# An mLSTM encoder block on eight cores: norm weights spread by TensorE, convolution diagonals by chunk, c turned by TensorE

**Trace summary.** One profiled execution on the slowest core, in us unless ns is written; L12 is line 12 of the kernel. 1 busy time (PEld: TensorE's weight loads), 2 busy tenths in 40 slices (PEclk: granted clock), 3 DMA queues, 4 the chain that ended last, 5 costly groups with the idle time before them and its releaser, 6 DMA issues.

```text
span 848.3 us, 16020 instructions; the slowest of 8 cores (830.4 to 848.3 us)
## 1 busy us (share of the span) xinstructions
PE 685.2 (81%) x5128; PEld 420.4 (50%) x5128; DVE 426.5 (50%) x895; ACT 370.7 (44%) x670; POOL 207.1 (24%) x302
## 2 busy tenths in 40 slices
PE   0299868989988687677755788999999999999665
PEld 0146434556544344344433574666666666666532
DVE  2352324433447667746556272556565556555444
ACT  2253434565644736536524352333334444434321
POOL 4410202131200000001011041333333333333243
PEclk9999999999999989999997899999999999999978
DMA  8561756394995893565999983555545454555301
GB/s 203 83 137 32 140 160 123 91 162 105 182 220 171 212 218 113 168 193 133 214 188 168 181 170 92 142 123 140 141 124 139 125 142 129 145 128 138 120 26 74
DMA packets 97633, 120.79 MB, mean 142 GB/s; under 512 B 48320, under 2 KB 66496, under 8 KB 96528
## 3 DMA queue, kind: packets, MB, share of 16 engines
q1 hardware_dynamic: 87280, 106.89, 48.8%
q0 software_dynamic: 10272, 12.89, 12.4%
HBM read 83.18 MB, written 39.08 MB: 144 GB/s over the span
## 4 chain that ended last, share of the span: by engine, by line
PE 57%; DVE 13%; issue 11%; ACT 6%; DMA 5%; POOL 3%; SPq 3%; DVEq 1%; ACTq 0%; POOLq 0%
PE ps_mm L1499 12%; PE ps_mm L1287 10%; PE ps_mm L1456 8%; PE ps_mm L1444 5%; PE ps_mm L1303 5%; DVE sb_cs L1165 3%; PE ps_pd L1408 3%; DMA sb_w_out<-w_out 2%; DVE sb_xn L1034 2%; PE ps_bb L1395 2%; DVE sb_vaf L1108 2%; ACT sb_hn L997 2%; SPq L514 2%; DMA SR_s<-sb_sr 1%; PE ps_bb L1392 1%
## 5 line engine op out<-in xcount | busy, mean ns | idle before, releaser
L1287 PE MATMUL ps_mm<-sb_ut,sb_w_mx 128*128 128x512 bf16 (+1 forms) x512 | 130.4, 405 | 11.5 <-DMA sb_ut<-sb_xn 5.8
L1165 DVE SCALAR_TENSOR_TENSOR sb_cs<-sb_cs,sb_gd,ps_pd 128x514 f32<-128x514 f32 x112 | 83.9, 749 | 31.3 <-PE ps_pd L1408 25.7
L945 ACT ACTIVATE sb_cb<-sb_cs,sb_gd 128x514 bf16<-128x514 f32 x120 | 85.6, 721 | 10.5 <-DVE sb_cs L1165 10.3
L1287 PEld LDWEIGHTS ps_mm<-sb_ut,sb_w_mx 128*128 128x128 bf16 x512 | 51.0, 104 | 73.0 <-issue 28.2
L887 ACT ACTIVATE sb_mxt<-ps_mm 128x512 bf16<-128x512 f32 (+1 forms) x64 | 37.8, 595 | 104.4 <-PE ps_mm L1287 104.3
L1303 PE MATMUL ps_mm<-sb_mxt,sb_cd 128*128 128x512 bf16 x320 | 79.4, 378 | 2.1 <-ACT sb_ctb L901 1.1
L1034 DVE SCALAR_TENSOR_TENSOR sb_xn<-sb_xt,sb_ssr,sb_g_in 128x1024 bf16<-128x1024 f32 x32 | 44.7, 1397 | 60.0 <-POOL sb_ssr L702 59.9
L963 ACT ACTIVATE sb_px<-ps_mm 128x512 bf16<-128x512 f32 x34 | 20.3, 596 | 110.2 <-PE ps_mm L1444 110.2
L803 POOL TENSOR_TENSOR sb_tt<-sb_tt,sb_c 128x1024 f32<-128x1024 f32 x15 | 31.9, 2126 | 144.4 <-DVE sb_tt L1205 144.4
L1499 PE MATMUL ps_mm<-sb_w_out,sb_ypt 128*128 128x512 bf16 x256 | 63.1, 391 | 4.0 <-DMA sb_w_out<-w_out 4.0
L1499 PE MATMUL ps_mm<-sb_w_out,sb_ym 128*128 128x512 bf16 x256 | 61.8, 385 | 1.6 <-POOL sb_ym L811 1.6
(11 more groups left out here) (160 smaller groups left out, 1223.1 us busy)
## 6 DMA issues: line engine op xcount, KB each, us to landing
sb_xt<-xl SPq DMA_DIRECT2D x32, 512.0 KB, 4.7
sb_oo<-xl SPq DMA_DIRECT2D x16, 512.0 KB, 8.3
out<-sb_oo SPq DMA_DIRECT2D x16, 512.0 KB, 3.6
HF_s<-sb_hf SPq DMA_DIRECT2D x14, 512.0 KB, 5.2
sb_hf<-HF_s SPq DMA_DIRECT2D x14, 512.0 KB, 8.5
VAR_s<-sb_var SPq DMA_DIRECT2D x16, 257.0 KB, 3.9
UT_s<-sb_ut SPq DMA_DIRECT2D x8, 512.0 KB, 5.1
C_s<-sb_ctb SPq DMA_DIRECT2D x4, 1024.0 KB, 7.4
```

The costliest lines, as they stand in the source:

```text
L945: e.activation(out=k.CB[T % 2][h][:, :, :], in_=k.CS[h][:, :, :], func=AF.Copy, scale=k.GD[:, T - 16, 4 * d + h:4 * d + h + 1]).then_inc(s ...
L1165: op = e.scalar_tensor_tensor(out=k.CS[h][:, :, :], in0=k.CS[h][:, :, :], scalar=scale, in1=k.PD[:, :, 0:257], op0=ALU.mult, op1=ALU.add)
L1287: op = e.matmul(ps[:, 0:n], lhsT=k.WMX[:, kc, cc * 128:(cc + 1) * 128], rhs=k.UT[b % 2][:, kc, 2:2 + n], start=(kc == 0), stop=(kc == 7))
```

**Old kernel.**

- time, median of 3 runs (lowest to highest): 850.82 us (847.4 to 875.88)
- the profiled execution: time; span of its slowest core: 849.39 us; 848.3 us
- TensorE busy, of the span: 685.2 us (81%)
- VectorE, ScalarE, GpSimd busy: 426.5, 370.7, 207.1 us
- TensorE busy from 0 to 30 us, and from 30 to 60 us: 3.04 us, 19.57 us
- TensorE busy from 400 to 480 us, in fours of 20 us: 15.17, 11.85, 10.61, 11.83 us
- TensorE busy from 520 to 850 us: 292.37 us
- the chain that ended last, by engine: TensorE 57%, VectorE 13%, issue 11%, ScalarE 6%, DMA 5%

**Computes.**

```python
u = rms_norm(h, norm_in_g)                    # 1024 features, 4096 tokens, 4 sequences
pool_x, pool_z, m_x, m_z = split(u @ w_in, 4)
y_pool = pool_mixer(pool_x, pool_w, pool_scale) * silu(pool_z)
c = silu(conv(m_x, conv_w) + conv_b)          # depthwise, 5 taps, centred
q, k, v = headwise(c, w_q), headwise(c, w_k), headwise(m_x, w_v)
h = mlstm(q, k, v, gates, forward) + mlstm(q, k, v, gates, backward)   # chunks of 128 tokens
y_m = (head_norm(h) * mh_norm_w + skip_w * c) * silu(m_z)
out = rms_norm(x + concat(y_pool, y_m) @ w_out, norm_out_g)
```

**Patch.** The identity comes in float32, and with the small table first on the sync queue. VectorE makes the bfloat16 identity and multiplies the float32 one by the norm weights into eight diagonal blocks; two matmuls with a matrix of ones spread the weights over the partitions, and ScalarE copies them out. The statistics of the first tiles run two ahead. The convolution diagonals are made per chunk of 128 channels (five taps at once, eight steps), next to the chunk's first projection. For tiles 16 to 31 c is turned by TensorE as for the others, and no longer stored by tokens; for the reverse scan tiles 30 to 16 are turned by a DMA transpose from the reloaded c (`ldct`). Four of the loads of the output weights are issued earlier. Not shown: two sizes of inputs, the size of a tile, and three waits that go with the store.

```diff
-        out.append((1.0, ([("xstat", 5)] if x == 5 else []) + [("xn", x)] + ([("xdma", x + 3)] if 5 <= x + 3 < 32 else [])))
-        ahead = [("xstat", x + 1)] if x + 1 < 32 and x != 4 else []
+        out.append((1.0, ([("xstat", 5)] if x == 5 else []) + [("xn", x)] + ([("xstat", x + 2)] if x < 3 else []) + ([("xdma", x + 3)] if 5 <= x + 3 < 32 else [])))
+        ahead = [("xstat", x + 1)] if 5 <= x < 31 else []
...
-    return ("U", 0, 28 + i // 4, i % 4)
+    if i < 4:
+        return ("mx", 7, 2 * i)
+    return ("U", 0, 28 + (i - 4) // 4, i % 4)
...
     if b == 0:
...
-            out.append((2.0, [("mx", 0, cc), ("mxh", cc)]))
+            out.append((2.0, [("cd", cc), ("mx", 0, cc), ("mxh", cc)]))
...
 def kv_list(T):
-    turn = [(0.5, [("cT", T), ("cTa" if T % 2 else "cTd", T)])] if T < 16 else []
+    turn = [(0.5, [("cT", T), ("cTa" if T % 2 else "cTd", T)])]
...
-    out = [(0.6, [("S", 0, T), ("srst", T), ("ctst", T)])] + list(kv) if d == 0 else []
+    out = [(0.6, [("S", 0, T), ("srst", T)])] + list(kv) if d == 0 else []
...
 def b_list(b):
...
-    out = [(2.0, ([("ct", T) for T in range(4 * b, 4 * b + 4)] if b >= 4 else []) + [("gate", b), ("gb1", b)]), (3.5, [("gexp", b), ("gln", b)])]
+    out = [(2.0, [("gate", b), ("gb1", b)]), (3.5, [("gexp", b), ("gln", b)])]
...
 def order():
-    steps = [("xdma", x) for x in range(5)] + [("cd", 0), ("xstat", 0), ("cd", 1)]
+    steps = [("xdma", x) for x in range(5)] + [("gdiag",), ("xstat", 0), ("grow", 0), ("grow", 1), ("xstat", 1)]
...
-        steps += [s for _, e in x_list([x]) for s in e] + {0: [("cd", 2)], 1: [("cd", 3)], 2: [("wld", "mx"), ("cd", 4)]}.get(x, [])
+        steps += [s for _, e in x_list([x]) for s in e] + {2: [("wld", "mx")]}.get(x, [])
...
+        if T >= 17:
+            steps += [("ldct", T - 1)]
...
 def mm_drain(st):
...
-    return {"cT": ("act", "cTa") if kind == "cT" and st[1] % 2 else ("dve", "cTd"), "xT": ("dve", "uTd") if kind == "xT" and st[1] % 2 else ("act", "uTa"), "mx": ("act", "mx"),
+    return {"grow": ("act", "grow"), "cT": ("act", "cTa") if kind == "cT" and st[1] % 2 else ("dve", "cTd"), "xT": ("dve", "uTd") if kind == "xT" and st[1] % 2 else ("act", "uTa"), "mx": ("act", "mx"),
...
-    k.CT_s = dscr("CT_s", [16, 128, D], BF16)
...
+    k.GDG = sb("gdg", [128, 8, 128], F32, o + 8256)
+    k.IDF = sb("idf", [128, 128], F32, o + 8256 + 4608)
+    k.ONE = sb("one", [128, 128], F32, o + 8256 + 4096)
...
 def sp_program(sp, k):
...
+    e.dma_start(out=k.IDF[:], in_=k.ident[:, :]).then_inc(s["c_idf"], 16)
+    e.dma_start(out=k.SM[:], in_=k.small[:, :]).then_inc(s["c_sm"], 16)
...
-            if x == 0:
-                e.dma_start(out=k.SM[:], in_=k.small[:, :]).then_inc(s["c_sm"], 16)
-                e.dma_start(out=k.G_IN[:], in_=k.bcast[:, 0:D]).then_inc(s["c_gin"], 16)
-            elif x == 4:
+            if x == 4:
...
-        elif kind == "ct":
-            T = a[0]
-            sp.after("act", "conv", T // 4, 7)
-            ct_free(sp, T)
-            e.dma_start_transpose(out=k.CT[T % 4][:].rearrange("p (c q) -> p c q", q=128),
-                                  in_=k.CTB[(T // 4) % 2][:, T % 4, :, :].rearrange("p c q -> p (c q)")).then_inc(s[f"ct{T % 4}"], 16)
-        elif kind == "ctst":
-            T = a[0]
-            sp.wait_ge(f"ct{T % 4}", 16 * (T // 4 - 3))
-            e.dma_start(out=k.CT_s[T - 16, :, :], in_=k.CT[T % 4][:]).then_inc(s[f"ctst{T % 4}"], 16)
...
         elif kind == "ldpw":
...
-            e.dma_start(out=k.SCL[:], in_=k.bcast[:, 2 * D:3 * D]).then_inc(s["c_pw"], 16)
-            e.dma_start(out=k.G_OUT[:], in_=k.bcast[:, D:2 * D]).then_inc(s["c_gout"], 16)
+            e.dma_start(out=k.SCL[:], in_=k.bcast[:, D:2 * D]).then_inc(s["c_pw"], 16)
+            e.dma_start(out=k.G_OUT[:], in_=k.bcast[:, 0:D]).then_inc(s["c_gout"], 16)
...
+            sp.wait_ge("srst", 16 * (T - 15))
+            e.dma_start(out=k.ST[T % 2][:, :, :], in_=k.SR_s[T - 16, :, :].rearrange("p (h t) -> p h t", t=128)).then_inc(s[f"ldqv{T % 2}"], 16)
+        elif kind == "ldct":
+            T = a[0]
...
-            sp.wait_ge(f"ctst{T % 4}", 16 * (T // 4 - 3))
-            e.dma_start(out=k.CT3[T % 2][:], in_=k.CT_s[T - 16, :, :]).then_inc(s[f"ldqv{T % 2}"], 16)
-            sp.wait_ge("srst", 16 * (T - 15))
-            e.dma_start(out=k.ST[T % 2][:, :, :], in_=k.SR_s[T - 16, :, :].rearrange("p (h t) -> p h t", t=128)).then_inc(s[f"ldqv{T % 2}"], 16)
+            if T <= 29:
+                sp.after("pe", "U", 1, T + 2, 3)
+            sp.wait_ge(f"ldc{T % 3}", 16 * (ldx_nth(T) - (1 if T % 3 == 1 else 0)))
+            e.dma_start_transpose(out=k.CT3[T % 2][:].rearrange("p (c q) -> p c q", q=128),
+                                  in_=k.C3[T % 3][:, :, :].rearrange("p c q -> p (c q)")).then_inc(s[f"ldqv{T % 2}"], 16)
...
-        lane.wait_ge("ct3", 64)
+        lane.after("act", "cTa", 31)
...
-    e.dma_start(out=k.IDB[:], in_=k.ident[:, :], max_dma_last_dim=4096).then_inc(s["c_idb"], 16)
...
+    e.memset(k.ONE[:], 1.0).then_inc(s["pool_one"], 1)
...
         elif kind == "cd":
...
-            pool.wait_ge("c_idb", 16)
+            pool.wait_ge("dve_idb", 1)
...
-            e.tensor_tensor(out=k.CD[:, j * 8:(j + 1) * 8, :], in0=k.IDB[:, :].unsqueeze(1).broadcast_to([128, 8, 128]),
-                            in1=k.CW[:, j * 8:(j + 1) * 8].unsqueeze(2).broadcast_to([128, 8, 128]), op=ALU.mult).then_inc(s["pool_cd"], 1)
+            e.tensor_tensor(out=k.CD[:, j * 5:(j + 1) * 5, :], in0=k.IDB[:, :].unsqueeze(1).broadcast_to([128, 5, 128]),
+                            in1=k.CW[:, j * 5:(j + 1) * 5].unsqueeze(2).broadcast_to([128, 5, 128]), op=ALU.mult).then_inc(s["pool_cd"], 1)
...
+            else:
+                pool.wait_ge(f"ldqv{T % 2}", 64 * ((31 - T) // 2 + (1 - T % 2)))
...
+        elif kind == "grow":
+            half = a[0]
+            act.after("pe", "grow", half)
+            e.activation(out=k.G_IN[:, half * 512:(half + 1) * 512], in_=mm(act, k, kind, half)[:], func=AF.Copy).then_inc(s["act_grow"], 1)
...
-                if b < 6:
-                    act.after("pe", "cT", 4 * (b - 2) + 3)
-                else:
-                    act.wait_ge("ct3", 16 * (b - 5))
+                act.after("pe", "cT", 4 * (b - 2) + 3)
...
         if kind == "xn":
...
-            dve.wait_ge("c_gin", 16)
+            dve.after("act", "grow", 1)
...
+        elif kind == "gdiag":
+            dve.wait_ge("c_idf", 16)
+            dve.wait_ge("c_sm", 16)
+            e.tensor_copy(out=k.IDB[:], in_=k.IDF[:]).then_inc(s["dve_idb"], 1)
+            e.tensor_tensor(out=k.GDG[:, :, :], in0=k.IDF[:, :].unsqueeze(1).broadcast_to([128, 8, 128]),
+                            in1=k.SM[:, 80:88].unsqueeze(2).broadcast_to([128, 8, 128]), op=ALU.mult).then_inc(s["dve_gdiag"], 1)
...
+        elif kind == "grow":
+            half = a[0]
+            pe.wait_ge("pool_one", 1)
+            pe.after("dve", "gdiag")
+            e.matmul(mm(pe, k, *st)[:], lhsT=k.ONE[:], rhs=k.GDG[:, 4 * half:4 * half + 4, :], start=True, stop=True).then_inc(s["pe_grow"], 1)
...
         elif kind == "conv":
...
-            pe.wait_ge("pool_cd", 5)
+            pe.wait_ge("pool_cd", cc + 1 if b == 0 else 8)
...
-                op = e.matmul(ps[:], lhsT=k.CD[:, j * 8 + cc, :], rhs=k.MXT[b % 2][:, cc, j:j + 512], start=(j == 0), stop=(j == 4))
+                op = e.matmul(ps[:], lhsT=k.CD[:, cc * 5 + j, :], rhs=k.MXT[b % 2][:, cc, j:j + 512], start=(j == 0), stop=(j == 4))
...
-                pe.wait_ge(f"ct{T % 4}", 16 * (T // 4 - 3))
+                pe.after(*(("act", "cTa", T) if T % 2 else ("dve", "cTd", T)))
...
-    bcast = np.concatenate([np.tile(v[None, :], (128, 1)) for v in (f(norm_in_g)[0], f(norm_out_g), f(pool_scale)[0])], 1)
+    bcast = np.concatenate([np.tile(v[None, :], (128, 1)) for v in (f(norm_out_g), f(pool_scale)[0])], 1)
...
-        small = np.concatenate([_pvec(f(conv_b)[0]), _pvec(f(mh_norm_w)[0]), _pvec(f(skip_w)[0]), _pvec(cw.reshape(-1)),
-                                np.tile(bias16[None, :], (128, 1))], 1)
+        small = np.concatenate([_pvec(f(conv_b)[0]), _pvec(f(mh_norm_w)[0]), _pvec(f(skip_w)[0]), np.ascontiguousarray(np.transpose(cw.reshape(5, 8, 128), (2, 1, 0)).reshape(128, 40)),
+                                np.tile(bias16[None, :], (128, 1)), _pvec(f(norm_in_g)[0])], 1)
```

More of the change, by code:

```diff
@@ L312, in build_program @@
     k.wg = din("wg", [128, 24 * 16])
-    k.small = din("small", [128, 80])
+    k.small = din("small", [128, 88])
     k.bmask = din("bmask", [128, 128])
-    k.bcast = din("bcast", [128, 3 * D])
+    k.bcast = din("bcast", [128, 2 * D])
     k.cst = din("cst", [128, 4 * 128])
@@ L358, in build_program @@
     k.BND = fresh("bnd", [128, N_BAND], BF16)
-    k.SM = fresh("sm", [128, 80], F32)
+    k.SM = fresh("sm", [128, 88], F32)
     k.GA = fresh("ga", [128, 16, 8], F32)
@@ L604, in sp_program @@
                 sp.after("pe", "U", 0, 30, 3)
```

(5 more changed lines are left out.)

**Effect.** Change in run time: +2.1%.

| | median us (lowest to highest) | runs | ratio to the kernel before, 95% interval |
|---|---|---|---|
| before | 849.97 (847.4 to 875.88) | 4 | |
| changed | 868.97 (863.05 to 870.7) | 4 | 1.0207 (1.0164 to 1.0251) |

The change makes the kernel 2.1% slower. The kernel before was measured anew beside each group of runs: 847.69 us beside the start alone, the turning alone, one chunk's diagonals and one eighth of the turns, and 851.95 us beside the last two experiments. Kernels of different groups are therefore compared by their ratios, and not by their microseconds.

A forecast was written before the change was run, and what follows sets the result against it. TensorE was taken as busy 81% of the span, idling mostly at the start and the last forward block. Gains of 11 + 11 less 5 and 2 give 15 us, plus 3 for the freed queue: about 833 us, range 818 to 845.

The forecast's parts named there:

- The start gains 11 us net: Start: first projection at 27 us instead of 40.48 us, a little held back by later weight parts; 11 us gained.
- Without transposes and stores at the last block, 11 us gained: Last forward block, at 419 us: the scan no longer waits for the sync queue's transposes and score store; 11 us less.
- Sixteen turns cost 5 us on the path: Forward scan: TensorE pays sixteen turns of 0.47 us, 8 us, about 5 on the path; evictions mostly hidden.
- 3 us added for the queue freed in the blocks before: Forward blocks before the last: 3 us more gained because the queue is freed there.
- The reverse scan loses 2 us at its first tile: Reverse scan: transposes run a tile ahead; only the first, behind tile 31's updates, may stall the scan; 2 us lost.
- The strongest way to end slower: transposes late at all fifteen tiles: Reverse scan: late transposes block TensorE 2.5 us at each of fifteen tiles, start gains only 3 us; about 876 us; slower: 0.05.

The follow-up runs named there:

- one chunk's diagonals: The whole change, but GpSimd makes only the first chunk's five convolution diagonals and all eight chunks use them: 858.96 us, ratio 1.0148 to the kernel before.
- one eighth of the turns: The whole change, but for tiles 16 to 31 only 128 of 1024 channels of c are turned and copied out: 862.55 us, ratio 1.0175.
- the last two experiments: Only the turning of c changed against the kernel before: with other steps in old order, 858.05 us; with plain copies for reverse-scan transposes, 866.43 us.

**Why the prediction was wrong.**

It forecast 833 us, about 18 us faster; the kernel became 19 us slower (868.97 us). The main cause is the order of the forward scan. Each engine follows one order, which is made by spreading several lists of steps by their weights. The sixteen new turns of c were put into the lists as weighted steps, and this moved other work: 115 of 1,780 other steps. With only the turning of c changed the kernel took 867.27 us (ratio 1.0245), and with the same turning, but every other step of the computation in its old place, 858.05 us (ratio 1.0081). The difference of 0.0164 is 14 us of 850 us. The step that failed is that the turns, 8 us of work with 5 us on the path, were priced as an addition to an order that otherwise stays: what the merge of the lists does to the old steps was put at nothing, without a reason.

Added up from the stages (medians of eight cores), the way to the first forward output, at tile 16, became 2.0 us longer where 11 us were to be gained. From there to the end of the forward scan 10.3 us were lost, where the terms for the stores (11 gained), the turns (5 lost) and the freed queue (3 gained) came to 9 us gained. The reverse scan lost 6.6 us where 2 were forecast. That is 18.9 us together.

Point by point:

- *The start gains 11 us net.* The first half was nearly right: the first projection starts 11.4 us earlier, at 28.8 us where 27 us were forecast. What failed is that the gain would last, but for "a little" held back by late weights. With only the start changed the kernel took 847.9 us against 847.69 us. Block 0, the first four tiles, grew from 36.3 to 45.5 us, since the making of the convolution diagonals on GpSimd moved from the time of the loads into it. A scaling of an input tile on VectorE beside a GpSimd diagonal took 2.20 us instead of 1.28 us; TensorE waited 3.3 and 3.5 us for such steps, and behind them its granted clock fell to 1.2 GHz for 15.8 us of the block, from none before. With seven of eight diagonal steps left out, block 0 took 40.0 us. The whole kernel then took 858.96 us (ratio 1.0148, against 1.0207 with all of them), but the two intervals overlap.

The Trainium skill, page "SBUF — State Buffer", section "SBUF: two separate sides", says that GpSimd and a VectorE operation with two inputs in SBUF take a shared port pair in turn, each for a whole instruction. The trace agrees: a scaling that starts at 35.30 us beside a diagonal that ends at 36.42 us would by that rule end 1.28 us after it, at 37.70 us; it ended at 37.50 us. The scalings at 50.36 and 56.16 us, beside diagonals too, also ended 0.2 us before the time so worked out.

- *Without transposes and stores at the last block, 11 us gained.* The queue's stall did vanish: the chain no longer holds the sync queue or the store of the scores there. But from tile 28's to tile 31's scores only 1.5 us were gained in the median (41.2 to 39.7 us). The stall read from the chain of one core stood mostly over time in which TensorE had other work: in the 26.4 us from 419.4 us, in which the chain before sits with the queue and the store, TensorE was busy for 15.4 us. The term was seven times too large, and the new order took 4.9 us back just before it (17.0 to 21.9 us). There the second half of a pool projection had slid behind the sums of the gates, so that TensorE waits 2.70 us instead of 0.93 us and the gates' exponentials come 7.45 us instead of 3.27 us after ScalarE's table load.

- *Sixteen turns cost 5 us on the path.* The size was about right: with only an eighth of each turn done, the three forward blocks were 2.7 us shorter and the last one 1.3 us. The three blocks had grown by 6.9 us, though; with the other steps in the old order the growth was 2.2 us.

- *3 us added for the queue freed in the blocks before.* Little or nothing of it is to be seen: with the turns in the old order those blocks took 155.9 us, not less than the 153.7 us of before, and the turns themselves are worth about 3 us of that.

- *The reverse scan loses 2 us at its first tile.* The mechanism was another one. The first state update that needs a transposed c, at tile 30, was hardly late (0.7 us). But the next transpose falls together with the last load of output weights, and the first output projection waits for that: 5.5 us from tile 30's to tile 29's update. With plain copies in place of the transposes this stage took 18.6 us, and 24.8 us with them (the turning alone).

- *The strongest way to end slower: transposes late at all fifteen tiles.* It did not happen: from tile 29's update to the end 329.5 us became 329.9 us. The kernel ended slower by a way that the prediction did not name.

The clock runs through all of it. From the first projection to tile 29's reverse update a core spent 49 us at 1.2 GHz in the mean of eight before, 84 us after, 66 us with the start alone, 70 us with the turning alone and 53 us with the turning in the old order. An added wait can thus cost more than itself: in block 0 of the two profiled slowest cores TensorE's waits for VectorE grew by 3.6 us, from 3.2 to 6.8 us, and the block by 8.1 us, from 38.0 to 46.1 us. The Trainium skill, page "TensorE: Matmul & The Clock Gate", section "What's actually happening", says that the slow state is the default and that activity lifts it. The trace agrees so far as that a fall follows a wait: on the slowest core from 59.2 to 69.4 us, as the 3.5 us wait before 59.84 us ends.

What is left open: the ratio of 1.0081 with the old order is a loss of 7 us. The stages put 2.2 us of it in the forward stretch, 1.4 us before it, 1.0 us before tile 28 and 3.8 us at the output weights, with 2.3 us gained between tile 28 and tile 31; no run took these apart in the whole time. The old order was tried only without the new start, so the time of the whole change in that order is not known. Nor was the early loading of four rows of output weights tried by itself.

**What to carry to other kernels.**

Where a fixed order is made by spreading lists, a new step moves all others: compare the order of the old steps before pricing the new one, and try the step with weight 0 if it should only slip in. The lead of a start can be eaten by the stage behind it, as here where the making of the diagonals was moved into that stage; look at which engine the moved work runs beside. A wait read from the chain of one core is not what its removal gives: look at how long the engine that matters stood idle in that time.

**What the runs showed of the hardware.**

- A matmul group's price doubles at the lower granted clock: eight 128x512 matmuls took 1.74 us at 2.4 GHz and 3.41 us at 1.2 GHz, behind a wait of 3.5 us. Block 0 is long or short with it also where its work is unchanged: of the 24 cores of the three kernels that keep the old start, six had 16 to 17 us at 1.2 GHz in it and took about 44 us, and the others, with 0 to 3.4 us, 36 to 38 us. TensorE's longest wait in the block was 2.1 to 2.3 us on those six and 1.4 to 2.4 us on the others, so the length of the wait alone does not tell whether the clock falls.
- DMA transposes between SBUF buffers slow plain loads that are in flight with them: a 1,280 KB load took 18.3 to 26.4 us over the cores beside transposes and 14.4 to 17.5 us beside plain copies of the same bytes. With the turns in the old order, and the same transposes, it took 14.9 to 24.5 us, so not every core is hit.
- GpSimd's steps suffer as well as VectorE's: a diagonal step of five taps took 1.25 us at 35.17 us and 1.65 us in the mean of the seven in block 0.
